# A reordered routing, marks on GpSimd, earlier weight requests, and identity products in TensorE's waits: a two-layer hybrid encoder step on one core

## The chip, the cores and the metric

One core of a Trainium2 chip runs the whole program. A time is the device time of one execution in microseconds; lower is better. Engines: TensorE (PE; its weight loads are listed apart as PEld), VectorE (DVE), ScalarE (ACT), GpSimd (POOL), SyncE (SP), which issues most DMAs, and 16 DMA engines. TensorE's clock has two levels, 1.2 and 2.4 GHz; the profile gives the granted clock as a share of the upper one.

## The reference

Two layers on 576 tokens (512 of a prompt and 64 of a running stream, each against its past). Layer 0 mixes tokens with forgetting attention and stick-breaking attention, layer 1 with latent attention. Each layer then does, for all tokens:

```python
x = layer_norm(ALPHA * x + mix @ w_out)
g_idx = argmax(x @ w_group + b_group)                   # one of 4 groups
e_sel = (x @ w_router + b_router)[g_idx]                # 8 logits of that group
top_v, top_i = top_k(e_sel, 2); top_w = softmax(top_v)
f = g_gate * sum(top_w * swiglu_expert(x))              # 32 experts, hidden 256
x = layer_norm(ALPHA * x + f)
```

All arrays are f32. The weights of one expert are 3 MiB, of one layer's 32 experts 96 MiB.

## The kernel before

Every engine has its own hand-written queue of steps; semaphores order them. One pass runs: attention 0, mixture 0, first combine with the down projections of attention 1, attention 1, mixture 1, last combine. The change touches the mixtures and the first combine.

**Output projection and routing (`MixOut`).** Tokens lie in five tiles of at most 128, numbered so that tile 0 has the 64 stream tokens. TensorE multiplies tile after tile by `w_out` (`out_proj`, 16 steps of three products in a reduced f32 format, eight steps for each half of the columns). VectorE adds and normalises (`add_norm`), TensorE transposes the new rows (`turn_x`, L1285) and multiplies them by the router's weights (`logits`, 8 plain f32 products, L1297). VectorE then chooses group and experts (`choose`, L1410 on), TensorE counts each token's rank within its expert by products with a triangle and with ones (`ranks`, L1309 and L1312), VectorE works out each token's seat from the rank (`seat`, L1463 on) and writes marks: for each tile and choice a 128x64 and a 128x32 matrix of zeros and ones (L1473, L1474). TensorE multiplies the marks into lists of tokens for each expert (`own_lists`, L1320); VectorE turns these into indices (`row_lists`). `ROUTED` does this in two goes: tiles 0 to 2 (go 0) and tiles 3 and 4 (go 1). For go 0 choosing and ranks are done early, but `seat(0)` stands on VectorE behind `choose([3])` and ahead of the bias and choice of tile 4.

**The experts (`mixture`).** A block is up to 64 tokens of one expert. GpSimd gathers its rows (L1801), TensorE transposes them (L1855), multiplies by gate and up (`up`, L1865), transposes the hidden rows (L1873) and multiplies by down (L1882); ScalarE and VectorE work between; GpSimd scatters the result (L1812). Blocks 0 to 29 are written out, one chain; the last ones run in a loop of trips of two, chains of their own. Weights go through a ring of six places (`w_gu`, 2 MiB each, and `w_dn`, 1 MiB each). SP asks for the weights of a later block in a place when TensorE has done with the old ones (`gu_used`, `dn_used`; L1118, L1130).

**Filling the ring (`MixOut.sync`, L1223 on).** The first places lie on rooms that the output projection uses until its end, so SP waits: two gate/up places after `y_ready` 1 (those of the unsplit `w_out`), three more and four down places after `y_ready` of all tiles, the last after the logits. The places named `rest` lie on the high halves of `w_out` (one for each half of the columns) and on the low half of the first columns.

**First combine (`combine`, with `m`).** VectorE sums the two expert results and normalises; TensorE transposes (L2219), multiplies by the latent weights (L2231, 32 records for each tile) and transposes the latents.

PSUM has eight banks: `y(t)` takes banks 4 and 5 or 6 and 7, the counts bank 1, the lists bank 0; the experts use bank 7 for the second transposed hidden block.

Of the kernel before, what the change touches and what calls it, by code (L numbers as in the profile page):

```python
# [15 lines left out]
ALU = mybir.AluOpType  # L16
# [190 lines left out]
def split_matmul(nc, dst, a, b, first, last):  # L207

    (ah, al), (bh, bl) = a, b
    nc.tensor.matmul(dst, r32(ah), r32(bh), start=first, stop=False)  # L210
    nc.tensor.matmul(dst, r32(ah), r32(bl), start=False, stop=False)  # L211
    return nc.tensor.matmul(dst, r32(al), r32(bh), start=False, stop=last)  # L212


def banks(k, first, count):
# [940 lines left out]
class MixOut:  # L1156
# [7 lines left out]
    def __init__(self, k, c, tag, layer, r):  # L1164
# [24 lines left out]
            sem(n) for n in "p_in mixT_act mixT_dve y_ready y_read step var_done inv_done x_ready".split())  # L1189
        self.xt_ready, self.xt_copied, self.logit_mm, self.logit_done, self.out_sem = (  # L1190
            sem(n) for n in "xt_ready xt_copied logit_mm logit_done out".split())
        self.pad, self.blank, self.w_hi_done, self.w_lo_done = (sem(n) for n in "pad blank w_hi_done w_lo_done".split())
        self.gmax_done, self.gap_done, self.gexp_done, self.egap_done, self.hot_done, self.ranked, self.listed, self.lists_done, self.tokens_ready = (
            sem(n) for n in "gmax_done gap_done gexp_done egap_done hot_done ranked listed lists_done tokens_ready".split())
# [5 lines left out]
        self.cum = banks(k, 1, 1)[:, 0:(NT + 1) * NE]  # L1200
        self.lists = banks(k, 0, 1)[0:CB, 256:256 + NE]

    def lend(self, xgT, hidT, row):
# [19 lines left out]
    def sync(self, sp):  # L1223
        k, layer = self.k, self.layer
        sp.dma_start(self.g, k.ln_g[layer, 0:1, :].to_broadcast([P, D])).then_inc(self.p_in, 16)
        sp.dma_start(self.b, k.ln_b[layer, 0:1, :].to_broadcast([P, D])).then_inc(self.p_in, 16)
        sp.dma_start(self.wr, k.w_r[layer]).then_inc(self.p_in, 16)
        sp.dma_start(self.br, k.b_r[layer:layer + 1, :].to_broadcast([P, GROUPS + NE])).then_inc(self.p_in, 16)

        sp.wait_ge(self.w_lo_done, 2 * J)  # L1230
        sp.wait_ge(self.y_ready, 1)
        first = W_OUT_AT[layer]
        prefetch_gate_up(k, sp, layer, [first, first + 1])

        sp.wait_ge(self.y_ready, NT)
        rest = [n for n in range(DEEP - 1) if n not in (first, first + 1)]
        if layer == 0:
            prefetch_gate_up(k, sp, layer, rest[0:1])
            rest = rest[1:]
        for n in range(3):  # L1240
            prefetch_down(k, sp, layer, [n])
            prefetch_gate_up(k, sp, layer, rest[n:n + 1])
        prefetch_down(k, sp, layer, [3])

        sp.wait_ge(self.logit_done, NT)
        prefetch_gate_up(k, sp, layer, [5])
        prefetch_down(k, sp, layer, [4, 5])

    def tensor(self, pe):
# [13 lines left out]
        def out_proj(i, first, last):  # L1263
            q = i - 1
            if first == 0:
                pe.wait_ge(self.mixT_act, q + 1)
                pe.wait_ge(self.mixT_dve, q + 1)
                if i >= 2:
                    pe.wait_ge(self.y_read, i - 1)
            for n in range(first, last):  # L1270
                h, j = n // J, n % J
                if i == 1:
                    pe.wait_ge(self.w_lo_done, n + 1)
                part = lambda a: a[:, q % 2, j, :]
                done = split_matmul(nc, self.y(i)[:, h * BANK:(h + 1) * BANK], (part(self.mix_hi), part(self.mix_lo)),
                                    (self.w_hi[h][:, j, :], self.w_lo[h][:, j, :]), j == 0, j == J - 1)
            if last == 2 * J:
                done.then_inc(self.y_ready, 1)

# [21 lines left out]
        def ranks(n):  # L1301

            a, b = ROUTED[n]
            b = b if b < NT else NT + 1
            pe.wait_ge(self.hot_done, n + 1)
            flat = lambda lo, hi: self.both[:, lo:hi, :].rearrange("p t e -> p (t e)")
            if a == 0:
                pe.wait_ge(self.blank, 2)
            nc.tensor.matmul(self.cum[:, a * NE:b * NE], k.tri[:], flat(a, b), start=True, stop=False)  # L1309
            for d in range(1, b):  # L1310
                lo = max(0, a - d)
                last = nc.tensor.matmul(self.cum[:, (lo + d) * NE:b * NE], k.ones[:], flat(lo, b - d), start=False, stop=(d == b - 1))  # L1312
            last.then_inc(self.ranked, 1)

        def own_lists(n):
            a, b = ROUTED[n]
            pe.wait_ge(self.listed, n + 1)
# [13 lines left out]
            turn_x(t - 1)  # L1331
        logits(NT - 2)
        ranks(0)
        turn_x(NT - 1)
        logits(NT - 1)
        ranks(1)
        own_lists(0)
        own_lists(1)

    def scalar(self, act):  # L1340
        k, nc = self.k, self.nc
# [39 lines left out]
    def vector(self, dve):  # L1381
# [74 lines left out]
        def seat(n):  # L1456
# [4 lines left out]
            for t in tiles:  # L1461
                for c_ in range(2):
                    last = v.scalar_tensor_tensor(self.junk[:, c_, t, :], k.iota[:, 0:NE], e_of[:, c_, t:t + 1],  # L1463
                                                  self.cum[:, t * NE:(t + 1) * NE], ALU.is_equal, ALU.mult, accum_out=rank[:, c_, t:t + 1])
            steps.then(last)
            part = lambda x: x[:, :, a:b]
            v.scalar_tensor_tensor(part(held), part(rank), float(CB), part(k.slot_id), ALU.is_lt, ALU.mult)
            steps.then(v.tensor_tensor(part(place), part(rank), part(turn_f), ALU.add))
            steps.then(v.tensor_scalar(part(flag), part(place), float(CB), -float(CB), ALU.is_ge, ALU.mult))
            steps.then(v.tensor_tensor(part(place), part(place), part(flag), ALU.add))  # L1470
            for t in tiles:
                for c_ in range(2):
                    v.tensor_scalar(self.hot_p[:, c_, t, :], k.iota[:, 0:CB], place[:, c_, t:t + 1], None, ALU.is_equal)  # L1473
                    last = v.tensor_scalar(self.hot_s[:, c_, t, :], k.iota[:, 0:NE], e_of[:, c_, t:t + 1], held[:, c_, t:t + 1], ALU.is_equal, ALU.mult)  # L1474
            last.then_inc(self.listed, 1)

        copy_mix(0)
        copy_mix(1)
# [18 lines left out]
        v.tensor_copy(k.xT[:, 4:8, (NT - 1) * P:NT * P],  # L1497
                      self.xtr[:, BANK:].rearrange("p (j q) -> p j q", q=P)).then_inc(self.xt_copied, 1)
        choose([NT - 2], False)
        seat(0)  # L1500
        add_bias(NT - 1)
        choose([NT - 1], True)
        seat(1)

        lst, far, tok, lists = self.lst, self.far, self.tok, self.lists
        dve.wait_ge(self.lists_done, 1)
        row_lists(v, steps, lists, far[:], tok[:], self.r["tokens"][:, 0:NE], self.r["slots"][:, 0:NE], self.tokens_ready)
        steps.then(v.tensor_copy(self.count[:], self.cum[:, NT * NE:(NT + 1) * NE]))

    def gpsimd(self, pool):  # L1510
        k = self.k
        pool.memset(k.xT[:, :, HALF:P], 0.0).then_inc(self.pad, 1)
        pool.memset(self.mixT[:, :, T:TP], 0.0).then_inc(self.blank, 1)
        pool.memset(self.both, 0.0).then_inc(self.blank, 1)
        for t in range(NT):
            inverse_std(k, pool, t, self.mv, self.var_done, self.inv_done)


ROUTED = [(0, 3), (3, NT)]
# [149 lines left out]
def mixture(k, tag, layer, r, combined):  # L1669
# [79 lines left out]
    with ExitStack() as c:  # L1749
        after = combined(c)  # L1750
        with nc.Block() as block:
# [95 lines left out]
            def _(pe):  # L1847
# [52 lines left out]
                    turn_hid(b, s, trip)  # L1900
                    down(b, s, trip)

                each_block(pe, step, turn_x, last)
                after["tensor"](pe)

            @block.scalar
# [80 lines left out]
def combine(k, c, tag, r, m=None):  # L1987
# [222 lines left out]
    def tensor(pe):  # L2210
# [24 lines left out]
        def turn(t):  # L2235
# [8 lines left out]
                nc.tensor.transpose(tr[:, BANK + j * P:BANK + j * P + rows], ckv[0:rows, t, j * P:(j + 1) * P], k.ident[0:rows, 0:rows])  # L2244
            nc.tensor.transpose(tr[0:ROPE, BANK + 2 * P:BANK + 2 * P + rows], kr[0:rows, t, :], k.ident[0:rows, 0:rows]).then_inc(turned, 1)

        turn_x(0)
        for t in range(NT):
            down(t)
            if t + 1 < NT:  # L2250
# [149 lines left out]
```

## Time and profile before

| | |
|---|---|
| median of 3 runs | 1378.1 us (1374.76 to 1378.41) |
| the profiled execution's own time, and its span | 1374.84 us, 1373.0 us |
| TensorE busy, mean granted clock | 1157.7 us (84%), 0.924 |
| VectorE, ScalarE, GpSimd busy | 687.7, 425.0, 244.9 us |
| moved by DMA | 290.75 MB |

Busy times overlap, so they don't add up to the span. A DMA share of 1 means that all 16 DMA engines had a packet under way all the time. In a timeline the products of one step stand merged as x16; their time runs from the first one's start to the last one's end, so that it holds one product's run-out.

### The profile page before, as it was taken

To read this page: it belongs to the slowest core of one execution; us is meant where nothing else is said; L and a number is where in the kernel's file an instruction comes from. 1 tells how busy PE (TensorE), PEld (TensorE's weight loads), DVE (VectorE), ACT (ScalarE), POOL (GpSimd) and SP (SyncE) were. 2 spreads that over 40 slices of the span, in tenths; PEclk is the share of its full clock that TensorE was granted. 3 is DMA by queue.
4 is the path that set the end of the run, shared out by engine and by line. 5 is a ranking of instruction groups with operands and counts; after the bars stand their busy time and mean duration, and the time that the engine had idled before them with its cause. 6 is when DMAs were issued, how large, how long until landed. Compare 5 with 4: busy or idle time off the path is not lost. (4 is left out here: it accounts for less than half of the span.)

```text
span 1373.0 us, 24006 instructions
## 1 busy us (share of the span) xinstructions
PE 1157.7 (84%) x8036; PEld 805.7 (59%) x8036; DVE 687.7 (50%) x1867; ACT 425.0 (31%) x965; POOL 244.9 (18%) x367
## 2 busy tenths in 40 slices
PE   7999999889669988785796999999897699878760
PEld 5888899758645544442454766767486455434430
DVE  6777766675725422221643555565757254222227
ACT  5666666651112110111221444454611121111011
POOL 1222333311033222212100000000010232221123
PEclk9999999989679999998798999999997799999995
DMA  5222333353799999996701300000136999999965
GB/s 187 81 80 79 111 120 113 117 202 135 289 362 378 373 382 372 381 394 245 249 1 41 135 17 16 16 16 18 43 154 266 370 369 368 380 377 382 396 254 199
DMA packets 94687, 290.75 MB, mean 212 GB/s; under 512 B 13744, under 2 KB 24048, under 8 KB 94080
## 3 DMA queue, kind: packets, MB, share of 16 engines
q1 hardware_dynamic: 82720, 265.90, 52.8%
q0 software_dynamic: 10560, 18.90, 4.4%
q10 hardware_dynamic: 1312, 4.72, 0.9%
q8 instruction: 55, 0.90, 0.3%
q14 instruction: 40, 0.33, 0.1%
HBM read 275.91 MB, written 29.29 MB: 222 GB/s over the span
## 5 line engine op out<-in xcount | busy, mean ns | idle before, releaser
L1865 PE MATMUL psum<-w_gu,moe_xgT 128*64 128x256 f32 x1968 | 261.9, 411 | 67.6 <-DMA w_gu<-in_w_gate_up 52.1
L1865 PEld LDWEIGHTS psum<-w_gu,moe_xgT 128*64 128x64 f32 x1968 | 153.9, 146 | 158.7 <-issue 112.7
L1913 ACT ACTIVATE moe_silu<-psum 64x256 f32<-64x256 f32 x64 | 24.1, 377 | 333.3 <-PE psum L1865 292.3
L1938 DVE COPY moe_xgT<-psum 128x512 f32<-128x512 f32 x64 | 44.2, 691 | 162.1 <-PE psum L1855 161.2
L1812 POOL DMA_INDIRECT y_d<-mix,moe_slots x60 | 55.5, 925 | 358.0 <-DVE mix L1951 358.0
L210 PE MATMUL psum<-x_hi,ab_w_hi 128*128 128x288 f32 x384 | 115.5, 301 | 4.4 <-DVE ab_k_tok L964 3.3
L211 PE MATMUL psum<-x_lo,ab_w_hi 128*128 128x288 f32 x384 | 113.5, 296 | 0.0
L212 PE MATMUL psum<-x_hi,ab_w_lo 128*128 128x288 f32 x384 | 113.4, 295 | 0.0
L1946 DVE COPY moe_hidT<-psum 128x128 f32<-128x128 f32 x64 | 18.6, 291 | 141.9 <-PE psum L1873 140.3
L1882 PE MATMUL psum<-w_dn,moe_hidT 128*64 128x512 f32 x352 | 85.1, 604 | 2.2 <-issue 2.2
L1918 ACT ACTIVATE mix<-psum 64x512 f32<-64x512 f32 x64 | 37.7, 589 | 135.2 <-PE psum L1882 135.2
L210 PEld LDWEIGHTS psum<-x_hi,ab_w_hi 128*128 128x128 f32 x384 | 72.1, 188 | 7.4 <-issue 6.7
L211 PEld LDWEIGHTS psum<-x_lo,ab_w_hi 128*128 128x128 f32 x384 | 72.2, 188 | 0.3
L212 PEld LDWEIGHTS psum<-x_hi,ab_w_lo 128*128 128x128 f32 x384 | 72.1, 188 | 0.0
L1951 DVE COPY mix<-psum 64x512 f32<-64x512 f32 x64 | 44.4, 694 | 52.7 <-PE psum L1882 52.7
L849 ACT ACTIVATE mla_probs<-mla_score,mla_small 128x128 f32<-128x128 f32 (+4 forms) x80 | 48.2, 603 | 57.8 <-DVE mla_small L1000 56.8
L1801 POOL DMA_INDIRECT mix<-x_d,moe_tokens x54 | 51.0, 944 | 61.3 <-issue 61.3
L653 PE MATMUL psum<-mla_kh,mla_q 96*128 96x128 f32 (+4 forms) x160 | 59.6, 479 | 0.9 <-DVE mla_q L947 0.9
L1855 PEld LDWEIGHTS psum<-ident,mix 64*128 64x128 f32 x432 | 31.7, 141 | 38.3 <-issue 38.3
L1855 PE MATMUL psum<-ident,mix 64*128 64x64 f32 x432 | 39.1, 232 | 17.2 <-DMA mix<-x_d,moe_tokens 17.2
L2231 PE MATMUL psum<-mix,xT 128*128 128x512 f32 (+3 forms) x160 | 48.8, 464 | 3.2 <-ACT xT L2177 3.1
L608 PE MATMUL psum<-mla_wq,mla_cqT 128*128 128x192 f32 (+1 forms) x240 | 45.0, 343 | 7.0 <-DVE mla_probsT L906 5.2
(333 smaller groups left out, 2235.1 us busy)
## 6 DMA issues: line engine op xcount, KB each, us to landing
w_gu<-in_w_gate_up SPq DMA_DIRECT2D x54, 2048.0 KB, 24.9
w_dn<-in_w_down SPq DMA_DIRECT2D x44, 1024.0 KB, 24.7
xT<-in_w_down SPq DMA_DIRECT2D x20, 1024.0 KB, 22.6
w_gu<-in_w_gate_up SPq DMA_DIRECT2D x10, 1536.0 KB, 19.9
combine_ys<-y_d SPq DMA_DIRECT2D x16, 512.0 KB, 7.4
xT<-in_w_gate_up SPq DMA_DIRECT2D x10, 512.0 KB, 22.4
xT<-cum_d SPq DMA_DIRECT2D x8, 544.0 KB, 7.2
w_q<-in_w_ab SPq DMA_DIRECT2D x8, 512.0 KB, 6.9
```

Source lines behind the costliest of these rows:

```text
L210: nc.tensor.matmul(dst, r32(ah), r32(bh), start=first, stop=False)
L211: nc.tensor.matmul(dst, r32(ah), r32(bl), start=False, stop=False)
L212: return nc.tensor.matmul(dst, r32(al), r32(bh), start=False, stop=last)
L608: group = lambda dst, pairs: [nc.tensor.matmul(dst, a, b, start=(n == 0), stop=(n == len(pairs) - 1)) for n, (a, b) in enumerate(pairs)][-1]
L653: last = nc.tensor.matmul(slot(u)[0:rows, 0:min(width, BANK)], q, key[:, 0:min(width, BANK)], start=True, stop=True)
L849: nc.scalar.activation(at_unit(probs, u)[0:rows], at_unit(score, u)[0:rows], ACT.Exp, scale=-1.0, bias=small[0:rows, u % NT, 0:1], accum_o ...
L1801: pool.indirect_dma_start(out=xg[n], out_offset=None, in_=k.x_d[:, :], in_offset=bass.IndirectOffsetOnAxis(ap=idx, axis=0), bounds_check=T ...
L1812: pool.indirect_dma_start(out=k.y_d[:, :], out_offset=bass.IndirectOffsetOnAxis(ap=idx, axis=0), in_=yo[n], in_offset=None, bounds_check=2 ...
L1855: last = nc.tensor.transpose(xtr(s)[:, j * CB:(j + 1) * CB], xg[n][:, j * P:(j + 1) * P], k.ident[side(n), side(n)])
L1865: last = nc.tensor.matmul(gu(s)[h * CB:(h + 1) * CB, 0:EH], xgT[:, s, j, :], gate_up_tile(k.w_gu[n], j)[:, h * EH:(h + 1) * EH], start=(j ...
L1882: last = nc.tensor.matmul(y(s)[h * CB:(h + 1) * CB, :], hidT[:, s, j, :], w_dn[n][:, j, h * BANK:(h + 1) * BANK], start=(j == 0), stop=(j ...
L2231: last = nc.tensor.matmul(z(t)[0:ROWS[t], lo:hi], k.xT[:, j, t * P:t * P + ROWS[t]], k.w_latent[:, j, lo:hi], start=(j == 0), stop=(j == J ...
```

## The change

1. SP asks for two gate/up places as soon as the first eight steps of the last output tile are done (semaphore `half_done`), since high and low half of the first columns are not read any more. The other places keep their waits, in another order.
2. VectorE does `seat(0)` after the choice of tile 4, and without its marks. The ranks of the second go get a PSUM bank of their own.
3. GpSimd writes the twelve marks of the first go.
4. TensorE multiplies the identity by its first 64 columns, into a PSUM bank that is not in use at the time, a fixed number of times at eight places (8, 5, 40, 10 and 65 in the routing of each layer, 5 after the first transpose of each chain of blocks, 110 and 8 in the first combine).

```diff
+def stay_busy(k, times):
+    for _ in range(times):
+        k.nc.tensor.matmul(k.psum[:, 7, 0:HALF], k.ident[:], k.ident[:, 0:HALF], start=True, stop=True)
...
         prefetch_gate_up(k, sp, layer, [first, first + 1])
+        rest = [n for n in range(DEEP - 1) if n not in (first, first + 1)]
+        sp.wait_ge(self.half_done, 1)
+        prefetch_gate_up(k, sp, layer, [rest[0], rest[2]])
+
         sp.wait_ge(self.y_ready, NT)
-        rest = [n for n in range(DEEP - 1) if n not in (first, first + 1)]
-        if layer == 0:
-            prefetch_gate_up(k, sp, layer, rest[0:1])
-            rest = rest[1:]
-        for n in range(3):
-            prefetch_down(k, sp, layer, [n])
-            prefetch_gate_up(k, sp, layer, rest[n:n + 1])
-        prefetch_down(k, sp, layer, [3])
+        prefetch_down(k, sp, layer, [0])
+        prefetch_gate_up(k, sp, layer, [rest[1]])
+        prefetch_down(k, sp, layer, [1, 2, 3])
...
+                if i == NT - 1 and n == J - 1:
+                    done.then_inc(self.half_done, 1)
...
         ranks(0)
+        pe.wait_ge(self.y_read, NT - 1)
+        stay_busy(k, 8)
         turn_x(NT - 1)
+        stay_busy(k, 5)
         logits(NT - 1)
+        stay_busy(k, 40)
         ranks(1)
         own_lists(0)
+        stay_busy(k, 10)
         own_lists(1)
+        stay_busy(k, 65)
...
-            steps.then(v.tensor_tensor(part(place), part(place), part(flag), ALU.add))
+            moved = v.tensor_tensor(part(place), part(place), part(flag), ALU.add)
+            if n == 0:
+                moved.then_inc(self.seated, 1)
+                return
+            steps.then(moved)
...
         choose([NT - 2], False)
-        seat(0)
         add_bias(NT - 1)
         choose([NT - 1], True)
+        seat(0)
         seat(1)
...
+        pool.wait_ge(self.seated, 1)
+        for t in range(*ROUTED[0]):
+            for c_ in range(2):
+                pool.tensor_scalar(self.hot_p[:, c_, t, :], k.iota[:, 0:CB], self.place[:, c_, t:t + 1], None, ALU.is_equal)
+                last = pool.tensor_scalar(self.hot_s[:, c_, t, :], k.iota[:, 0:NE], self.e_of[:, c_, t:t + 1], self.held[:, c_, t:t + 1],
+                                          ALU.is_equal, ALU.mult)
+        last.then_inc(self.listed, 1)
...
-                each_block(pe, step, turn_x, last)
+                def first(b, s, trip):
+                    turn_x(b, s, trip)
+                    stay_busy(k, 5)
+
+                each_block(pe, step, first, last)
...
+        stay_busy(k, 110)
         turn_x(0)
+        stay_busy(k, 8)
         for t in range(NT):
             down(t)
```

## Rows read from the trace of the kernel before

**Rows 1.** The page, part 2: the span in 40 equal slices.

```profile
PEclk9999999989679999998798999999997799999995
DMA  5222333353799999996701300000136999999965
```


**Rows 2.** Windows, layer 1: start:end, length, busy us (records), PEclk, DMA share, GB/s.

```profile
1035.30:1041.80 6.50, 6.47 (x33) 5.24 (x31) 4.58 (x36) 0.00 (x0) 0.00 (x0) 1.00 0.02 8
1042.90:1045.70 2.80, 2.63 (x22) 2.52 (x22) 2.22 (x6) 0.00 (x0) 1.52 (x1) 1.00 1.00 404
1045.80:1079.80 34.00, 15.13 (x80) 12.93 (x82) 15.68 (x97) 3.49 (x13) 7.64 (x8) 0.50 1.03 381
```


**Rows 3.** Timeline of SP, layer 1: start us, length, issue.

```profile
1040.93 0.37 SPq L1130 DMA_DIRECT2D w_dn<-in_w_down  x1
...
1081.97 0.38 SPq L1118 DMA_DIRECT2D w_gu<-in_w_gate_up  x1
```


**Rows 4.** DMA queues, 1041 to 1081.97 and 352.4 to 394.8: packets, MB.

```profile
q1 hardware_dynamic: 3507, 13.72, 90.0%
...
q1 hardware_dynamic: 3542, 13.86, 89.1%
```


**Rows 5.** Timeline of TensorE, layer 1 (records merged; idle time before them in brackets).

```profile
1030.74 1.87 PE L1297 MATMUL psum<-mix_small,xT 128*128 128x36 f32 x16
...
1040.74 1.03 PE L1285 MATMUL psum<-ident,early_x 128*128 128x128 f32 x8
...
1044.97 0.56 PE L1312 MATMUL psum<-moe_hidT,ones 128*128 128x64 f32 x4
1047.03 1.97 PE L1285 MATMUL psum<-ident,early_x 128*128 128x128 f32 x8 [1.50 <-DVE early_x L1545]
1049.78 3.63 PE L1297 MATMUL psum<-mix_small,xT 128*128 128x36 f32 x16 [0.79 <-DVE xT L1497]
...
1059.88 2.23 PE L1312 MATMUL psum<-moe_hidT,ones 128*128 128x96 f32 x10
1062.05 1.62 PE L1320 MATMUL psum<-moe_xgT 64*64 64x32 f32 x12
1065.32 1.06 PE L1320 MATMUL psum<-moe_xgT 128*64 128x32 f32 x8 [1.65 <-DVE moe_xgT L1474]
1074.73 1.09 PE L1855 MATMUL psum<-ident,mix 64*128 64x64 f32 x8 [8.34 <-DMA mix<-x_d,moe_tokens]
1076.74 5.20 PE L1865 MATMUL psum<-w_gu,moe_xgT 128*64 128x256 f32 x32 [0.93 <-issue]
```


**Rows 6.** Timeline of VectorE, layer 1.

```profile
1052.56 0.25 DVE L1463 SCALAR_TENSOR_TENSOR moe_xg<-iota,mix_e_of,psum 128x32 f32<-128x32 f32 x1
...
1056.59 0.16 DVE L1407 TENSOR_TENSOR glog<-psum,mix_small 128x4 f32<-128x4 f32 x1
```


**Rows 7.** Groups by form on GpSimd: busy us, mean ns of one.

```profile
L1086 POOL TENSOR_SCALAR ab_bias<-xT,cum_tok 128x128 f32<-128x128 f32 x8 | 4.4, 554 | 31.2 <-DVE ab_small L1000 29.5 <-DVE ab_score L1011 1.7
...
L303 POOL TENSOR_SCALAR blocks_at<-iota 128x8 f32<-128x8 f32 x1 | 0.2, 245 | 0.1
```


**Rows 8.** Layer 0: a window, and the timeline of TensorE.

```profile
356.30:393.70 37.40, 18.27 (x95) 15.33 (x95) 16.11 (x98) 3.49 (x13) 8.50 (x9) 0.50 1.03 377
...
352.18 1.03 PE L1285 MATMUL psum<-ident,early_x 128*128 128x128 f32 x8
...
388.70 6.17 PE L1865 MATMUL psum<-w_gu,moe_xgT 128*64 128x256 f32 x32 [0.93 <-issue]
```


**Rows 9.** Timeline of TensorE around the first combine.

```profile
641.92 1.94 PE L1882 MATMUL psum<-w_dn,moe_hidT 128*64 128x512 f32 x8 [1.11 <-issue]
659.13 1.97 PE L2219 MATMUL psum<-ident,early_x 128*128 128x128 f32 x8 [15.27 <-DVE early_x L2073]
662.21 11.60 PE L2231 MATMUL psum<-mix,xT 128*128 128x512 f32 x32 [1.11 <-ACT xT L2177]
...
675.80 9.31 PE L2231 MATMUL psum<-mix,xT 128*128 128x512 f32 x32 [1.11 <-ACT xT L2177]
```

More of the change, by code:

```diff
@@ L1191, in __init__ @@
             sem(n) for n in "xt_ready xt_copied logit_mm logit_done out".split())
-        self.pad, self.blank, self.w_hi_done, self.w_lo_done = (sem(n) for n in "pad blank w_hi_done w_lo_done".split())
-        self.gmax_done, self.gap_done, self.gexp_done, self.egap_done, self.hot_done, self.ranked, self.listed, self.lists_done, self.tokens_ready = (
-            sem(n) for n in "gmax_done gap_done gexp_done egap_done hot_done ranked listed lists_done tokens_ready".split())
+        self.pad, self.blank, self.w_hi_done, self.w_lo_done, self.half_done = (
+            sem(n) for n in "pad blank w_hi_done w_lo_done half_done".split())
+        self.gmax_done, self.gap_done, self.gexp_done, self.egap_done, self.hot_done, self.ranked, self.seated, self.listed, self.listed_late, self.lists_done, self.tokens_ready = (
+            sem(n) for n in "gmax_done gap_done gexp_done egap_done hot_done ranked seated listed listed_late lists_done tokens_ready".split())
         self.mixT = k.mix[:, :, :].rearrange("p t d -> p (t d)").rearrange("p (j q) -> p j q", j=J)
@@ L1199, in __init__ @@
         self.lg = banks(k, 0, 1)
-        self.cum = banks(k, 1, 1)[:, 0:(NT + 1) * NE]
+        self.cum = [banks(k, 1, 1), banks(k, 6, 1)]
         self.lists = banks(k, 0, 1)[0:CB, 256:256 + NE]
@@ L1308, in ranks @@
                 pe.wait_ge(self.blank, 2)
-            nc.tensor.matmul(self.cum[:, a * NE:b * NE], k.tri[:], flat(a, b), start=True, stop=False)
+            nc.tensor.matmul(self.cum[n][:, a * NE:b * NE], k.tri[:], flat(a, b), start=True, stop=False)
             for d in range(1, b):
                 lo = max(0, a - d)
-                last = nc.tensor.matmul(self.cum[:, (lo + d) * NE:b * NE], k.ones[:], flat(lo, b - d), start=False, stop=(d == b - 1))
+                last = nc.tensor.matmul(self.cum[n][:, (lo + d) * NE:b * NE], k.ones[:], flat(lo, b - d), start=False, stop=(d == b - 1))
             last.then_inc(self.ranked, 1)
@@ L1316, in own_lists @@
             a, b = ROUTED[n]
-            pe.wait_ge(self.listed, n + 1)
+            pe.wait_ge(self.listed_late if n else self.listed, 1)
             for t in range(a, b):
@@ L1463, in seat @@
                     last = v.scalar_tensor_tensor(self.junk[:, c_, t, :], k.iota[:, 0:NE], e_of[:, c_, t:t + 1],
-                                                  self.cum[:, t * NE:(t + 1) * NE], ALU.is_equal, ALU.mult, accum_out=rank[:, c_, t:t + 1])
+                                                  self.cum[n][:, t * NE:(t + 1) * NE], ALU.is_equal, ALU.mult, accum_out=rank[:, c_, t:t + 1])
             steps.then(last)
@@ L1474, in seat @@
                     last = v.tensor_scalar(self.hot_s[:, c_, t, :], k.iota[:, 0:NE], e_of[:, c_, t:t + 1], held[:, c_, t:t + 1], ALU.is_equal, ALU.mult)
-            last.then_inc(self.listed, 1)
+            last.then_inc(self.listed_late, 1)
         copy_mix(0)
@@ L1507, in vector @@
         row_lists(v, steps, lists, far[:], tok[:], self.r["tokens"][:, 0:NE], self.r["slots"][:, 0:NE], self.tokens_ready)
-        steps.then(v.tensor_copy(self.count[:], self.cum[:, NT * NE:(NT + 1) * NE]))
+        steps.then(v.tensor_copy(self.count[:], self.cum[1][:, NT * NE:(NT + 1) * NE]))
     def gpsimd(self, pool):
```

## The prediction

> **What bounds the kernel now.** I read the page's 40 slices first [rows 1]. The DMA line stands at 9 in two long stretches, slices 12 to 18 and 32 to 38: the two mixtures of experts. There the stream of weights sets the time. PEclk shows where TensorE ran below 2.4 GHz; the 6 and 7 in slices 11 and 12 and the two 7 in slices 31 and 32 are the two routings.
>
> Next come the windows around the routing of layer 1 [rows 2]. Until 1041.8 the DMA engines idle (share 0.02). From 1042.9 they are full (1.00 to 1.03), all through the routing and the gathers, and the page's DMA line keeps them so through the experts [rows 1]. The end of the layer is therefore set by when the stream starts and by any hole in it. A faster routing alone buys nothing, because the ring of six places is still filling meanwhile.
>
> How near is a hole? After `y_ready` SP asks for four gate/up blocks of 2 MiB and six down blocks of 1 MiB, 14.68 MB. When the first place comes free in layer 1 (1081.97, SP's next issue [rows 3]), 13.72 MB have moved [rows 4]; 0.96 MB are left, 2.4 us at the 404 GB/s of [rows 2]. In layer 0 the same count leaves 0.82 MB, 2.0 us. So the stream has 2 us of cover. If the first place comes free later than that, all later weights are late by the excess.
>
> What sets that first release is TensorE's row of steps [rows 5]: the last output tile ends at 1040.74, then `turn_x`, `logits`, `ranks`, `own_lists`, the wait for the gather until 1074.73, and `up` of block 0, which ends at 1081.94. In between it idles in small waits, and the clock is at 0.50 from 1045.8 to 1079.8.
>
> **The change, part by part.**
>
> *Two places asked for early.* `half_done` comes after step 8 of 16 of the last output tile. The stretch from 1035.3 to 1041.8 holds its last 24 records beside a `turn_x` of 1.03 us [rows 2, 5]; 6.47 less 1.03 is 5.4 us, so SP asks that much before 1040.74. The DMA engines idle there [rows 2], and 4.2 MB outlast 5.4 us. The ring is full 5.4 us earlier: 1079.0 instead of 1084.4 in layer 1, 391.4 instead of 396.8 in layer 0. This is worth up to 5.4 us a layer, but only if the first place comes free by then. If it comes later, the ring stands full and idle and the early asking is worth nothing. Behind SP's new wait stand only the remaining prefetches, which come later anyway; that the down block of place 0 now comes behind two gate/up blocks delays nobody, as it is wanted only after the first `up`.
>
> *Routing reordered.* `seat(0)` ran on VectorE from 1052.56 to 1056.59 ahead of `add_bias(4)` and `choose([4])` [rows 6]. It moves behind them and loses its twelve marks: 4.0 us off the chain to `ranks(1)`. The extra PSUM bank for the second ranks, and TensorE's wait for `y_read` of tile 3 (read before tile 4 was multiplied), cost nothing: both are over before the step behind them can run.
>
> *Marks on GpSimd.* Twelve `tensor_scalar` on 128x64 and 128x32. No such row exists; the nearest are 0.245 us (128x8) and 0.554 us (128x128) [rows 7], so 2.9 to 6.6 us. Behind its new wait for `seated` stand only the gathers, which need the lists anyway. I take 5 us. They begin when `seat(0)` is done, some 10 us ahead of `own_lists(0)` in the sum below, and cost nothing.
>
> *The multiplications of the identity.* This decides. One is a plain f32 product with a 128x128 stationary and 64 columns. Its like is in `logits` and in the first `ranks`: each f32 product there leaves two records (8 products, x16; 2 products of 64 columns, x4) [rows 5]. Sixteen records take 1.87 us at the full clock and 3.63 us at half. With the last one's run-out taken off, one product is about 0.225 us at 2.4 GHz and 0.45 us at 1.2 GHz. That `logits` moves only 36 columns in the same 0.11 us per record as a transpose moves 128 (8 in 1.03) says that loading the 128-column stationary sets this, not the columns. The bounds are 0.11 us (one record, full clock; rival C) and 0.45 us. So 8, 5, 40, 10, 65 and 5 products are 1.8, 1.1, 9, 2.3, 14.6 and 1.1 us at full clock, double at half. TensorE works in order: what is longer than its wait pushes the real step behind it.
>
> At which clock? In layer 1 it falls at 1045.8, after `logits(3)` and `ranks(0)`, in layer 0 at 356.3, in the same place [rows 2, 8]. The first added product stands behind `ranks(0)`, too late to prevent that. It comes back at 1079.8 and 393.7, only when `up` streams 256-column products densely [rows 2, 5, 8]. The twelve records of `ranks(1)` back to back, of the same kind as the added ones, did not bring it back. I take half clock to the first `up`.
>
> Layer 1, from 1045.5 [rows 5]: 8 products 3.6, `turn_x(4)` 1.97, 5 products 2.25, `logits(4)` 3.63: 1057.0. 40 products 18: 1075.0, where `choose([4])` was long done. `ranks(1)` 2.8, `own_lists(0)` 1.6, 10 products 4.5 (they hide `seat(1)`, 3.1), `own_lists(1)` 1.1: 1085.0. 65 products 29.2: 1114.2; the gather, some 8 us, lies inside. `turn_x(0)` 1.1, 5 products 2.25, `up` 5.2: first release at 1122.7 instead of 1081.94. The ring ran dry at 1079.0. From an issue to flowing bytes is about 1.2 us (asked at 1040.93, share still 0.02 to 1041.8) [rows 2, 3], so the stream goes on at 1123.9 instead of 1084.4: 39.5 us lost.
>
> Layer 0 has the same steps from 352.18, 82 us in layer 1, with some 0.5 us more for a `ranks(0)` partly at half clock and 1.0 us more for an `up` of 6.17 [rows 8]: first release near 435.6, stream at 436.8 instead of 396.8, 40 us lost.
>
> *First combine.* The 110 products start behind the last `down`, which ends at 643.86; the clock is still full there (it fell while TensorE idled for 15.27 us before 659.13 [rows 9]). 110 x 0.225 = 24.8 us, to 668.6. `turn_x(0)` 1.04, 8 products 1.8 (for a wait of 1.1), `down(0)` at full clock 9.3 (as the next tile's): 680.7 instead of 673.8. TensorE is the bound from there on, so +6.9 us.
>
> *5 products in the trip.* They stand ahead of `up` of block 30, at the end of the layer where TensorE chains; 1.1 us against the copy's wait of 0.93: 0.2 us a layer.
>
> Sum: 39.5 + 40 + 6.9 + 0.4 = 87 us on the profiled execution's 1374.8 us: **1461 us**. The median of the runs shown, 1378.1, is 3.3 us higher and lies inside the range.
>
> A sentence of the Trainium skill speaks against this half clock: in "TensorE: Matmul & The Clock Gate", section "Why this matters for your kernels", TensorE is to be kept busy continuously to get to the full clock. It is the first rival's rule. By [rows 5] the densely issued `ranks(1)` did not bear it out, but that stretch was short.
>
> **The rivals.**
>
> *A. The products do hold or regain the full clock.* For it: they run on without a gap, which no small-product stretch of this trace does. Against it: the fall lies ahead of them. Layer 1 then: 1.8, 1.0, 1.1, 1.9 to 1051.3; 9 to 1060.3; `ranks(1)` 1.4; `own_lists(0)` 0.8 and 2.3; `own_lists(1)` at 1064.9, to 1065.4; 14.6 to 1080.0; 0.6, 1.1 and a full-clock `up` of 3.7 (layer 0's 6.17, of which 5.0 at half clock): 1085.5, and the stream 2.3 us late; layer 0 by the same offsets 1.4 us. With 7.3 us from the combine and the trips: 1386 us. If marks cost 6.6 us, `own_lists(0)` waits to 1063.6 and this becomes about 1390. By the page's rule it would be this time.
>
> *B. Half clock in one layer only.* What falls depends on where TensorE's thin stretch meets the clock's own timing. 40 + 2 + 7: 1424 us.
>
> *C. Faster: one product costs one record.* Then 65 products are 7.3 us and end before the gather, 40 are 4.5 us; the marks, to about 1061.2, set `own_lists`, which end at 1063.6; 8.3 us for the gather as now, 2 to the `up`, 3.7 for it: first release at 1077.7, and 389.2 in layer 0, before the ring is full. The 5.4 us come in both layers; the 110 products take 12.4 us, end at 656.2 before 659.13, and `down(0)` at full clock gives 3.2 us. 1374.8 - 14 = 1361 us. Against it stand all f32 rows: two records each, 64 columns too. It decides from about 0.14 us a product: below that the 65 fit into the gather's wait and the ring has no hole.
>
> *D. The combine's products also at half clock:* 49.5 us instead of 24.8, some 27 us more: near 1488 us. Against it: TensorE is dense at 2.4 GHz into the last `down`.
>
> **How the numbers follow.** Forecast (half clock in both layers) 0.52; B 0.20; A 0.12; C 0.10; D 0.04; rest 0.02. The forecast's own range is 1445 to 1475. To leave out no more than 2 in 10 the range has to reach down through B to A: 1384 to 1475. A change of 0.3% (4 us) is about what this kernel's runs can tell from none. Only C ends below that: faster 0.10, same 0.02, slower 0.88.
>
> **What would show it.** In the changed kernel's profile: two records of 0.11 or 0.22 us for each added product; PEclk 0.5 or 1.0 under them; TensorE busy, not waiting, ahead of `ranks(1)`, `turn_x(0)` of the first block and the first combine's `turn_x(0)`; SP's two issues 5.4 us before the last output tile ends; the DMA share at zero from about 38 us after that tile to the first release; `choose([4])` 3 to 4 us nearer to its logits; the marks done long before `own_lists(0)`. I am wrong if the DMA line shows no hole at the start of the experts, or if an added product leaves one record.

## The result, and the profile after

The changed kernel takes 1446.7 us (median of 5 runs, 1439.7 to 1450.4) where the kernel before takes 1376.2 us beside it: a ratio of 1.052, 95% interval 1.050 to 1.054, slower by 70.5 us. The forecast was 1461 us, with a range of 1384 to 1475. The profiled execution of the changed kernel was its fastest, 1439.7 us with a span of 1436.9.

The page's slices of the changed kernel, which answer to [rows 1]:

```profile
PEclk9999999999569999999998999999995599999995
DMA  5222334644729999996601200000438099999975
GB/s 179 77 85 75 107 107 132 220 160 193 282 72 373 374 380 379 379 394 256 221 1 56 112 16 16 19 28 1 159 139 330 25 373 371 361 380 383 389 295 197
```

At the start of either mixture of experts (slice 12, and slice 32) stands a hole that was not there: 72 and 25 GB/s, DMA at 2 and 0, TensorE's clock at 6 and 5. Before, these slices moved weights.

The windows around the routing of layer 1 (columns: stretch, its length, busy time and count of PE, PEld, DVE, ACT and POOL, granted clock, DMA share, GB/s), which answer to [rows 2]:

```profile
1067.60:1073.00 5.40, 5.40 (x26) 4.41 (x25) 3.71 (x34) 0.00 (x0) 0.00 (x0) 1.00 0.78 270
1073.00:1077.60 4.60, 3.49 (x32) 3.25 (x30) 4.06 (x6) 1.02 (x1) 1.32 (x1) 1.00 1.03 416
1077.60:1084.40 6.80, 6.80 (x35) 6.80 (x34) 2.80 (x9) 0.60 (x1) 0.20 (x1) 0.50 1.02 384
1084.40:1087.90 3.50, 3.50 (x33) 3.50 (x32) 2.92 (x22) 0.00 (x0) 0.00 (x0) 0.99 1.03 424
1087.90:1108.30 20.40, 20.40 (x102) 20.21 (x101) 6.33 (x49) 2.89 (x12) 5.28 (x12) 0.50 0.96 382
1108.30:1145.90 37.60, 37.60 (x182) 35.93 (x184) 1.53 (x7) 0.00 (x0) 7.67 (x8) 0.50 0.08 22
1145.90:1149.20 3.30, 2.85 (x28) 1.71 (x26) 0.31 (x1) 0.38 (x1) 0.00 (x0) 1.00 0.01 1
1149.20:1180.00 30.80, 30.32 (x244) 17.10 (x246) 11.45 (x28) 8.26 (x13) 7.49 (x8) 1.00 1.01 372
```

The stream of weights starts early now (share 0.78 in the 5.4 us before the last output tile ends), runs dry at 1108.3 and goes on at 1149.2: a hole of 40.9 us, in which little but the gathers moves (22 GB/s to 1145.9, then 1). From 1077.6 to 1145.9 TensorE is busy without a gap. The clock falls at 1077.6, comes back for one stretch of 3.5 us, falls again while products run on densely, and comes back for good at 1145.9, in the first `up`.

SP (start, length, issue), which answers to [rows 3]; L1124 is the gate/up load:

```profile
1067.70 0.92 SPq L1124 DMA_DIRECT2D w_gu<-in_w_gate_up  x2
...
1148.15 0.38 SPq L1124 DMA_DIRECT2D w_gu<-in_w_gate_up  x1
```

The two places are asked for at 1067.70, 5.3 us before the output tile ends (1072.95). The next issue, at the first release, waits until 1148.15.

TensorE in layer 1, which answers to [rows 5]; L218 are the added products, L1293 `turn_x`, L1305 `logits`, L1890 `up`:

```profile
1072.95 1.03 PE L1293 MATMUL psum<-ident,early_x 128*128 128x128 f32 x8
...
1077.58 3.63 PE L218 MATMUL psum<-ident 128*128 128x64 f32 x16
1081.00 1.91 PE L1293 MATMUL psum<-ident,early_x 128*128 128x128 f32 x8
1082.70 2.06 PE L218 MATMUL psum<-ident 128*128 128x64 f32 x10
1084.60 1.93 PE L1305 MATMUL psum<-mix_small,xT 128*128 128x36 f32 x16
1086.36 15.96 PE L218 MATMUL psum<-ident 128*128 128x64 f32 x80
...
1111.76 28.00 PE L218 MATMUL psum<-ident 128*128 128x64 f32 x130
...
1143.05 5.05 PE L1890 MATMUL psum<-w_gu,moe_xgT 128*64 128x256 f32 x32
```

Each product leaves two records. From 1077.58 to the end of this `up` no step carries an idle time in brackets: the waits of [rows 5] are filled, and overfilled. The 65 products take 28.0 us where TensorE waited 8.34 us for the gather. The first release comes 75.1 us after the last output tile (before: 41.2); layer 0 has the same, 75.2 us where it was 42.7.

GpSimd's marks by form, both layers (busy us, mean ns of one), the rows that [rows 7] stood in for:

```profile
L1539 POOL TENSOR_SCALAR moe_xgT<-iota,mix_e_of,mix_held 128x32 f32<-128x32 f32 x12 | 5.7, 472 | 0.0
L1538 POOL TENSOR_SCALAR moe_xgT<-iota,mix_place 128x64 f32<-128x64 f32 x12 | 5.3, 438 | 28.0 <-DVE mix_place L1484 28.0
```

TensorE around the first combine, which answers to [rows 9]:

```profile
670.34 1.94 PE L1907 MATMUL psum<-w_dn,moe_hidT 128*64 128x512 f32 x8 [1.48 <-issue]
672.21 24.78 PE L218 MATMUL psum<-ident 128*128 128x64 f32 x220
696.82 1.04 PE L2248 MATMUL psum<-ident,early_x 128*128 128x128 f32 x8
...
699.44 9.26 PE L2260 MATMUL psum<-mix,xT 128*128 128x512 f32 x32
708.53 1.04 PE L2248 MATMUL psum<-ident,early_x 128*128 128x128 f32 x8
```

From the last `down` to the second `turn_x` it is 708.53 - 670.34 = 38.2 us, before 31.7: 6.5 us more.

Where the time went, in the profiled executions: from the last output tile to the end of the last `down` in layer 0 322.6 after 291.7 us (+30.9), the combine +6.5, from the last output tile in layer 1 to the end 364.0 after 332.3 (+31.7). Sum 69.1 us. The two stretches ahead of the last output tile of a layer, which hold no added product, are 2.5 and 2.7 us shorter, which leaves the 63.9 us between the two spans; in the kernels below the first of these stretches varies between 349.2 and 352.5 us, so this is no gain of the change.

### The profile page after: what moved, and what is told of

The parts are those of the page before. It is cut to its first block and busy times, and to the rows that moved or that the text cites. A ratio compares the mean times of both kernels' runs of the same rounds, so it can differ in the third digit from the quotient of the medians.

```text
span 1436.9 us, 25582 instructions
## 1 busy us (share of the span) xinstructions
PE 1276.2 (89%) x8824; PEld 932.9 (65%) x8824; DVE 683.2 (48%) x1843; ACT 425.3 (30%) x965; POOL 256.1 (18%) x391
## 5 line engine op out<-in xcount | busy, mean ns | idle before, releaser
L1890 PE MATMUL psum<-w_gu,moe_xgT 128*64 128x256 f32 x1968 | 255.1, 403 | 64.5 <-DMA w_gu<-in_w_gate_up 49.4
L1890 PEld LDWEIGHTS psum<-w_gu,moe_xgT 128*64 128x64 f32 x1968 | 150.5, 143 | 153.0 <-issue 104.6
L218 PE MATMUL psum<-ident 128*128 128x64 f32 x788 | 142.5, 369 | 0.0
L218 PEld LDWEIGHTS psum<-ident 128*128 128x128 f32 x788 | 140.5, 282 | 1.4 <-issue 0.8
L1826 POOL DMA_INDIRECT mix<-x_d,moe_tokens x54 | 51.1, 947 | 86.8 <-issue 48.8
L855 ACT ACTIVATE mla_probs<-mla_score,mla_small 128x128 f32<-128x128 f32 (+4 forms) x80 | 48.2, 603 | 57.2 <-DVE mla_small L1006 56.2
L211 PE MATMUL psum<-mix_w_lo,mix_mix_hi 128*128 128x512 f32 x128 | 49.8, 389 | 0.0
L614 PE MATMUL psum<-mla_wq,mla_cqT 128*128 128x192 f32 (+1 forms) x240 | 43.5, 335 | 7.0 <-DVE mla_probsT L912 5.2
```

The lines of the kernel that those rows point to most:

```text
L218: k.nc.tensor.matmul(k.psum[:, 7, 0:HALF], k.ident[:], k.ident[:, 0:HALF], start=True, stop=True)
L855: nc.scalar.activation(at_unit(probs, u)[0:rows], at_unit(score, u)[0:rows], ACT.Exp, scale=-1.0, bias=small[0:rows, u % NT, 0:1], accum_o ...
L1826: pool.indirect_dma_start(out=xg[n], out_offset=None, in_=k.x_d[:, :], in_offset=bass.IndirectOffsetOnAxis(ap=idx, axis=0), bounds_check=T ...
L1890: last = nc.tensor.matmul(gu(s)[h * CB:(h + 1) * CB, 0:EH], xgT[:, s, j, :], gate_up_tile(k.w_gu[n], j)[:, h * EH:(h + 1) * EH], start=(j ...
```

## The experiments

The theory: products longer than the wait that they fill push back the first release, and the weights stream late by that. The rivals: the reordering, the marks or the early asking bear the loss; or the clock does, and would have given it back.

**Without any product.** The eight calls of `stay_busy` are left out.

```
-        stay_busy(k, 8)
...
-        stay_busy(k, 65)
```

> All added products of the identity are left out; the reordering, the marks on GpSimd and the two early places stay. Theory (the products, longer than the waits that they fill, hold back the first release of a ring place): nearly all of the loss is gone. In the changed kernel's trace the marks took 5.3 us; without products they begin when seat(0) has its places, about 1057.6 in layer 1 of the kernel before, and end at 1062.9, so own_lists(0) now waits for them and the lists are done about 0.8 us earlier than before. First release about 40.4 us after the last output tile (before 41.2), ring dry at 38.3, a hole of about 3 us in place of 41, and the stream about 2 us earlier than before in each layer: 1372 us. Rival 1 (the reordering, GpSimd's marks or the early asking bear the loss): well above 1376, at least 1400. Rival 2 (the early asking is worth its whole 5.4 us a layer): 1365 us.

Measured 0.9999 of the kernel before (0.9983 to 1.0015): the whole loss is the products'. The expected gain of 2 us a layer was not seen. TensorE, layer 1 (last output tile at 1040.19):

```profile
1063.58 2.48 PE L1328 MATMUL psum<-moe_xgT 64*64 64x32 f32 x20 [5.04 <-POOL moe_xgT L1534]
1074.45 1.08 PE L1875 MATMUL psum<-ident,mix 64*128 64x64 f32 x8 [8.39 <-DMA mix<-x_d,moe_tokens]
1076.46 6.60 PE L1885 MATMUL psum<-w_gu,moe_xgT 128*64 128x256 f32 x32 [0.93 <-issue]
```

`own_lists` waits 5.04 us for GpSimd, as expected, and ends 25.9 us after the output tile, not 24.8 (before: 25.6). `up` starts at half clock and takes 6.60 us. So the first release is at 42.9 us, and the hole is 5.8 us: the ring, asked for 5.4 us earlier, is full that much earlier and waits.

**The early asking alone**, put into the kernel before: the wait for `half_done` with its two gate/up loads, and the changed kernel's order for the places behind them.

```
+        sp.wait_ge(self.half_done, 1)
+        prefetch_gate_up(k, sp, layer, [rest[0], rest[2]])
+
         sp.wait_ge(self.y_ready, NT)
```

> The kernel before with the two early places alone. Theory (a place asked for early is worth only what lies between the old end of the ring's filling and the first release): the ring is full 5.4 us earlier, 38.3 us after the last output tile, the first release stays at 41.2 us, so a hole of about 4 us opens and 1.3 us a layer remain: about 1373.5 us. Rival (whole 5.4 us a layer): 1365 us. Rival (the transfers disturb the last output tile or the attention): above 1376 us.

1.0005 (0.9988 to 1.0022). The windows of layer 1:

```profile
1041.10:1079.30 38.20, 18.19 (x107) 15.91 (x107) 19.85 (x103) 4.51 (x14) 9.16 (x9) 0.56 1.01 382
1079.30:1083.10 3.80, 3.37 (x32) 2.21 (x28) 0.28 (x1) 0.38 (x1) 0.00 (x0) 0.94 0.10 28
```

The ring is full 38.2 us after the tile and a hole of 3.8 us opens, as worked out. The whole 5.4 us a layer are excluded. The 2.6 us in all that were expected (a ratio of 0.998) were not seen either: they lie just below the interval. Whether the early transfers cost that much elsewhere was not tested.

**The order and the marks alone**, without the early places (SP has its old order again) and without products. In TensorE's and SP's part of the changed kernel:

```
-                if i == NT - 1 and n == J - 1:
-                    done.then_inc(self.half_done, 1)
...
-        sp.wait_ge(self.half_done, 1)
-        prefetch_gate_up(k, sp, layer, [rest[0], rest[2]])
```

> The reordered routing with the marks on GpSimd, without the early places and without any product. Theory: the stream of weights sets the layer, the first release comes about 0.8 us earlier and the ring is still filling then, so no change: 1376 us, within 0.2%. Rival (the row of TensorE's steps sets the layer): 1.6 us less with the marks as priced, 8 us less if seat(0) leaves the chain wholly. Rival (marks on GpSimd hold up VectorE or the lists): slower by what they last, up to 10 us over both layers.

0.9993 (0.9980 to 1.0007): no change, as expected.

**The combine alone.** The products of the routing and the trip are left out, 110 and 8 stay.

```
-        stay_busy(k, 8)
         turn_x(NT - 1)
-        stay_busy(k, 5)
         logits(NT - 1)
-        stay_busy(k, 40)
...
-                    stay_busy(k, 5)
```

> Reordered routing, marks on GpSimd, early places, and of the products only the 110 and 8 of the first combine. Theory (110 at the full clock are 24.8 us against a wait of 15.6 us; the full clock gives back about 2.5 us in turn_x and down(0)): about 6.5 us over the kernel without products, a ratio to the kernel before of 1.0047. Rival (the full clock gives back what the products cost): no difference, 1.000.

1.0051 (1.0030 to 1.0071), and 38.2 us from the last `down` to the second `turn_x`, as in the changed kernel: the combine's 110 and 8 products cost about 7 us.

**Fewer in the combine.** The kernel without products gets 60 and 4 of them there:

```
-        stay_busy(k, 110)
+        stay_busy(k, 60)
         turn_x(0)
-        stay_busy(k, 8)
+        stay_busy(k, 4)
```

> As no_products, but 60 products of the identity ahead of the first combine's turn_x(0) and 4 behind it, in place of 110 and 8. Theory: 60 take 13.5 us at the full clock, less than the wait of 15.27 us there, and keep the clock up, so that turn_x(0) takes 1.04 instead of 1.97 us and down(0) 9.3 instead of 11.60 us: about 3.2 us less than no_products, near 1369 us. Rival (the clock falls in any case under the products): the same as no_products. Rival (the products hold up what feeds the combine): more than no_products.

0.9997 (0.9982 to 1.0012), no gain where 3.2 us were expected:

```profile
642.44 13.61 PE L218 MATMUL psum<-ident 128*128 128x64 f32 x120
658.59 1.97 PE L2242 MATMUL psum<-ident,early_x 128*128 128x128 f32 x8 [2.54 <-DVE early_x L2096]
```

All 60 ran at the full clock, but 2.54 us of waiting remained, and `turn_x(0)` behind it took 1.97 us, as at half clock before.

**Without the 65.**

```
         own_lists(1)
-        stay_busy(k, 65)
```

> The changed kernel without the 65 products ahead of the first block's turn_x(0); all others stay. Theory (each product longer than its wait moves the first release one for one): their 28.0 us give way to the wait for the gather, 8.4 us, so the first release comes 19.6 us earlier in each layer and the hole falls from 41 to 21 us: 39 us less than the changed kernel, a ratio to the kernel before of 1.024. Rival (the hole comes from the other 63, or the 65 lie in the gather's shadow): within 5 us of the changed kernel, 1.05.

1.0158 (1.0133 to 1.0184), so more than the expected part of the loss went. In layer 0 (last output tile at 350.63):

```profile
395.12 1.08 PE L1879 MATMUL psum<-ident,mix 64*128 64x64 f32 x8 [5.17 <-DMA mix<-x_d,moe_tokens]
...
398.46 5.69 PE L1889 MATMUL psum<-w_gu,moe_xgT 128*64 128x256 f32 x32
```

The first release comes 53.5 us after the tile, 21.7 earlier than in the changed kernel (layer 1: 21.8), and the hole is 19.1 us. The wait for the gather was 5.17 us here, not 8.4. The weights had run dry before the gather was asked for: from issue to landing the gathers of a layer took about 3 us (medians of 2.8 to 3.1), as in the changed kernel, and 7.3 to 7.7 us in the kernel before, beside the full weight stream. The two releases make 43.5 of the 49 us by which the loss shrank (70.5 to 21.8 us); the rest can't be placed, as the profiled execution of the changed kernel lies 7 us under its median.

**Products of 256 columns.** As many, at the same places of the routing:

```
+        k.nc.tensor.matmul(k.psum[:, 7, 0:EH], k.ident[:],
+            k.ident[:].unsqueeze(1).to_broadcast([P, EH // P, P]), start=True, stop=True)
```

> The changed kernel with the same number of added products at the same places, but those of the routing (8, 5, 40, 10 and 65) move 256 columns of the identity instead of 64. The kernel's own gate/up products move 256 columns at 0.116 us a record at the full clock, as the 64 columns do (0.113 us in the first combine), so nothing is longer at either clock. Theory (with few columns a record the products don't keep the clock up, with as many as the gate/up products they do, under which it came back in every layer): the clock stays up from about the 40 products on, these and all behind them take half as long, first release about 48 us after the last output tile instead of 75, a hole of 14 us instead of 41: about 54 us less than the changed kernel, a ratio to the kernel before of 1.01. Rival (the columns play no part in the clock): the changed kernel's time, a ratio of 1.05.

1.0464 (1.0437 to 1.0490). The clock did what was expected, the time did not. Layer 0, windows and TensorE (L224 are these products, `stay_wide` in the cuts below):

```profile
354.20:359.20 5.00, 5.00 (x19) 4.15 (x19) 1.46 (x3) 0.00 (x0) 0.00 (x0) 0.72 1.04 396
...
364.00:381.20 17.20, 17.20 (x81) 15.16 (x81) 4.52 (x36) 2.89 (x12) 5.29 (x12) 1.00 1.03 412
388.60:416.90 28.30, 28.30 (x133) 24.64 (x131) 0.84 (x6) 0.00 (x0) 6.87 (x7) 1.00 0.10 29
```

```profile
388.62 28.32 PE L224 MATMUL psum<-ident 128*128 128x256 f32 x130
...
418.77 3.67 PE L1896 MATMUL psum<-w_gu,moe_xgT 128*64 128x256 f32 x32
```

The clock came back inside the first eight products and stayed to the end of the routing; `up` took 3.67 instead of 4.75 us. But a record lasted 28.32 / 130 = 0.218 us at the full clock, as long as one of 64 columns at half, so that the first release still came 73.1 us after the tile. My 0.116 us from `up` did not carry over: there the stationary has 64 columns, and the two halves of the output go to different rows of PSUM. Which of the two makes it shorter was not tried. The Trainium skill, "TensorE: Matmul & The Clock Gate", section "Why this matters for your kernels", says that products with a small stationary whose outputs start at different partition groups run side by side; the 32 records of `up` in 3.67 us, 0.115 us each, against the 0.218 us here agree.

**Half as many of them** (4, 3, 20, 5, 32), each block then as long as the changed kernel's would be at the full clock.

```
-        stay_wide(k, 65)
+        stay_wide(k, 32)
```

> As columns_256, with half as many products in the routing (4, 3, 20, 5, 32). There the clock stayed up, but a record of 256 identity columns took 0.218 us, as a 64-column one does at half clock, so the time of each block of products was the same as in the changed kernel. Half as many therefore last what the changed kernel's would last at the full clock. Theory (each product longer than its wait moves the first release, and all else runs at the full clock): turn_x(4) at 6.3 us after the last output tile, 20 products to 19.1, own_lists(0) behind the marks to 22.0, the 32 to 39.1, first release at 44.8, stream at 45.9 against 44.2 before; with 6.8 us from the combine and the trips a ratio to the kernel before of 1.008. Rival (with half the products the clock falls again): first release at 60 or later, 1.03.

1.0099 (1.0075 to 1.0123). The first release was 46.6 us after the tile in layer 0 and 48.2 in layer 1, where the clock dipped for a few us under the products behind `own_lists(0)` (10 records in 3.71 us, in layer 0 in 2.43). Taken as a stand-in for the 64-column products at the full clock, this says that the loss would then have been 14 us instead of 70: most of it is the clock's, and the overlong counts alone would still have made the kernel slower.

**Towards a faster kernel.** Without products the marks on GpSimd set `own_lists(0)`. They are shared out, the 128x64 ones on GpSimd and the 128x32 ones on VectorE, and 72 products put before the combine; all others are left out:

```
             if n == 0:
                 moved.then_inc(self.seated, 1)
+                for t in tiles:
+                    for c_ in range(2):
+                        last = v.tensor_scalar(self.hot_s[:, c_, t, :], k.iota[:, 0:NE], e_of[:, c_, t:t + 1],
+                                               held[:, c_, t:t + 1], ALU.is_equal, ALU.mult)
+                last.then_inc(self.listed, 1)
                 return
...
-            pe.wait_ge(self.listed_late if n else self.listed, 1)
+            pe.wait_ge(self.listed_late if n else self.listed, 1 if n else 2)
...
-        stay_busy(k, 110)
+        stay_busy(k, 72)
```

> As the kernel without products, but with the twelve marks shared: the 128x64 ones on GpSimd, the 128x32 ones on VectorE at once behind the places; and 72 products ahead of the first combine's turn_x(0). Theory (without products own_lists(0) waits 5.0 us for the marks on GpSimd, and that sets the first release; the hole there is 5.8 us): six marks on GpSimd take 2.8 us less, own_lists(1) and the first release come 2.8 us earlier in each layer, and the hole shrinks by that; in the combine 72 products take 16.3 us for a wait of 15.6 us and the clock does not fall, 1.7 us less: together 7 us less, a ratio of 0.995. Rival (the first release does not set the stream any more): 1.000. Rival (the clock falls in the combine as it did behind 60 products): 0.996.

0.9961 (0.9939 to 0.9984). `own_lists` waits 2.15 us for GpSimd, the first release comes at 39.9 and 39.8 us. The combine gained nothing:

```profile
669.87 1.04 PE L2244 MATMUL psum<-ident,early_x 128*128 128x128 f32 x8
673.03 11.00 PE L2256 MATMUL psum<-mix,xT 128*128 128x512 f32 x32 [2.12 <-ACT xT L2202]
```

`down(0)` was done 2.4 us sooner than in the kernel before, counted from the last `down`. Then tile 1 waited 2.12 us instead of 1.11 for ScalarE's copy, and `down(1)` took 11.00 us instead of 9.31, so the third `turn_x` came no earlier.

The same kernel without the 72:

```
-        stay_busy(k, 72)
         turn_x(0)
```

> marks_shared without its 72 products: the control for the two kernels that follow, no product at all. Theory (in marks_shared the combine gained nothing, its second tile in the row waited for ScalarE and lost again what the first had won; the gain came from the first release, 39.8 us after the last output tile): the same time as marks_shared, a ratio of 0.996. Rival (the gain came from the combine): 0.999.

0.9944 (0.9926 to 0.9963). The gain is the first release's, as it stays without any product in the combine. `up` of layer 0:

```profile
385.49 5.57 PE L1887 MATMUL psum<-w_gu,moe_xgT 128*64 128x256 f32 x32 [0.93 <-issue]
```

Then the wait for the gather is filled, in one kernel with 14 and 2 products of 256 columns (below), in the other with 16 and 2 of `stay_busy` at the same two places:

```
         own_lists(1)
+        stay_wide(k, 14)
...
                     turn_x(b, s, trip)
+                    stay_wide(k, 2)
```

> marks_split with 14 products of 256 columns of the identity ahead of the first block's turn_x(0), where TensorE waits 8.3 us for the gather, and 2 behind it (also in the trip). Theory (256 columns bring the clock back within this wait): turn_x(0) takes 0.7 instead of 1.09 us and the first up 3.7 instead of about 6 us, the first release comes 2.6 us earlier in each layer, about 37 us after the last output tile, and the hole closes: a ratio of 0.993. Rival (the products are longer than the wait at half clock and eat the gain): 0.996 or more.

0.9907 (0.9889 to 0.9925), 1362.0 us: faster than both kernels.

```profile
372.40:381.30 8.90, 8.81 (x30) 6.97 (x29) 0.84 (x6) 0.00 (x0) 5.23 (x6) 0.72 1.04 394
```

```profile
372.49 8.72 PE L224 MATMUL psum<-ident 128*128 128x256 f32 x28
381.62 0.68 PE L1884 MATMUL psum<-ident,mix 64*128 64x64 f32 x8 [0.41 <-DMA mix<-x_d,moe_tokens]
382.24 1.13 PE L224 MATMUL psum<-ident 128*128 128x256 f32 x4
383.30 3.67 PE L1894 MATMUL psum<-w_gu,moe_xgT 128*64 128x256 f32 x32
...
1054.37 9.11 PE L224 MATMUL psum<-ident 128*128 128x256 f32 x28
1063.41 0.71 PE L1884 MATMUL psum<-ident,mix 64*128 64x64 f32 x8
```

In layer 0 the 14 end 0.41 us before the gather is there; in layer 1 they take 9.11 us where the wait had been 8.29, and no wait is left behind them. `up` takes 3.67 instead of 5.57 us, the first release comes 37.7 and 37.6 us after the tile, and no hole is left (DMA share 0.97 at the release of layer 1). Only with no hole is the early asking worth its whole 5.4 us a layer; by that estimate it makes 10.8 of the 12.1 us gained.

> marks_split with 16 products of 64 columns in the place of gather_256's 14, and 2 behind turn_x(0). Theory (64 columns don't bring the clock back): they take 7 us at half clock, fit into the wait, and change nothing: the first up still takes about 6 us, a ratio of 0.996 as marks_split. Rival (any product without a gap brings the clock back): the same as gather_256, 0.993.

0.9938 (0.9919 to 0.9957), as without products. Its six executions take 1363.0 to 1368.2 us, those with 256 columns 1359.6 to 1363.3:

```profile
373.10:380.20 7.10, 7.10 (x33) 6.90 (x32) 0.84 (x6) 0.00 (x0) 3.83 (x4) 0.50 1.02 406
```

```profile
373.13 7.09 PE L218 MATMUL psum<-ident 128*128 128x64 f32 x32
382.49 1.09 PE L1878 MATMUL psum<-ident,mix 64*128 64x64 f32 x8 [2.27 <-DMA mix<-x_d,moe_tokens]
...
384.55 5.53 PE L1888 MATMUL psum<-w_gu,moe_xgT 128*64 128x256 f32 x32
```

In the same wait, as dense, at 0.50 all through; `up` of layer 0 has its 5.53 us (layer 1: 5.09, with 256 columns 3.67 in both).

## Why the prediction came out as it did

- **What bounds the kernel.** Held. A first release that is late makes a hole in the stream, and the layer is late by it: +30.9 and +31.7 us. That the cover is small showed in the kernels without long products: first releases 42.9, 39.8 and 37.7 us after the tile (layer 1: 42.9, 40.0 and 37.6) gave 0.9999, 0.9944 and 0.9907.
- **The size of the layers' loss: the step that missed.** The forecast was 39.5 and 40 us, with half clock to the first `up`; measured are 31.7 and 30.9. In layer 1 the first release was forecast 82.0 us after the tile and came at 75.1. Of these 6.9 us, `logits(4)` is 1.9 (1.76 to the next start, forecast 3.63), the 40 products are 2.3 (15.7, forecast 18), and the 65 are 1.3, since a product takes 28.0 / 65 = 0.43 us at half clock, not 0.45; the other steps make the rest, less than 0.4 us each. (The forecast's terms add up to 86.8 us and so to 1461.6, not 1461.) Layer 0 had besides an `up` of 4.75 instead of 6.17 us.
- **Half clock to the first `up`.** It held in the main, and in part by luck. The reason given was that the clock falls ahead of the first product and that `ranks(1)`, dense for 2.8 us, had not brought it back. In the changed kernel it did come back, from 1084.4 to 1087.9 under `logits(4)` and the first of the 40 products (layer 0: 1.00 in 361.2 to 363.0), and then fell under the products themselves. That 64-column products let a full clock fall is not in the prediction, which has the same products hold it in the combine.
- **One product, two records.** Held: x788 of 394 products, 0.225 us at the full clock (24.78 / 110) and 0.43 at half. The prediction has the load of the stationary set a record's length, not the columns; 256 columns take twice as long at the same clock, so this can hold only while the columns are few.
- **The combine.** Held: 6.5 us against the forecast 6.9, and by itself a ratio of 1.0051.
- **Reordering.** `choose([4])` follows `choose([3])`, and `ranks(1)` waited 2.9 instead of 5.94 us in the kernel without products. In the changed kernel it bought nothing, as the products ran longer.
- **Marks on GpSimd.** 5.3 us a layer (5.28 us of POOL in the window from 1087.9), forecast 5. That they cost nothing held, but only behind the products; without these they are 5.04 us of wait in `own_lists(0)` and eat what `seat(0)` gave.
- **Early asking.** 5.3 us earlier, forecast 5.4, and worth nothing that could be measured without an earlier first release: shown by itself.
- **Rival A, the full clock.** The products did not hold it: TensorE ran without a gap from 1077.6 to 1145.9, and 64.8 of these 68.3 us were at 0.50. The rule that the Trainium skill gives in "TensorE: Matmul & The Clock Gate", section "Why this matters for your kernels", to keep TensorE busy continuously in order to reach the full clock, was not borne out by these 64-column products in the routing; with 256 columns in the same places the trace agrees with it. The time with the full clock, a ratio of 1.010 by the halved counts (nearly all at 1.00), is near the 1386 us that the rival gave (1.008).
- **Rival C** fell with the second record of each product, **B** with the same hole in both layers, **D** with the 24.78 us of the combine's 110 products at the full clock.

What stays open: why the clock stayed full under 24.8 us of 64-column products in the combine and fell under the first of 15.96 us of the same in the routing. The trip's 5 products were not tried alone.

## What to carry to other kernels

A filler on an engine that works in order should be no longer than its wait at the lower clock as well, and it pays only if the real step behind it is on the path: here 14 products of 256 columns in the gather's wait (and 2 behind it) gave 0.3 to 0.4%, and 65 of 64 columns cost some 22 us a layer. Take the filler's shape from a stretch of the same trace in which the clock came back, and its price from a row with the same stationary and output. A prefetch that is asked for earlier into a full ring is worth only as much as the first release comes earlier too.

## What the runs showed of the hardware

- The granted clock fell from 1.00 to 0.50 at 1087.9 while 64-column products ran without a gap, and stayed there for 58 us of dense work. In the same places with 256 columns it rose within 5 us (0.72 in 354.2 to 359.2) and held at 1.00 in the windows shown.
- A GpSimd mark took 0.44 us on 128x64 and 0.47 us on 128x32, where it does two operations instead of one: half the elements made it no shorter. On VectorE six 128x32 marks took 1.39 us.
- TensorE waited 4.9 to 5.2 us for the first gather where the weights had run dry before it (without the 65), and 8.2 to 9.1 us in kernels where they still streamed, [rows 5] among them. From issue to landing a gather took about 3 us there and 7.3 to 7.7 us in the kernel before (medians).
